# The head of a hybrid decoder layer: x turned tile by tile into eight PSUM banks

**Profiler page.** The page is one execution under the profiler, slowest core; times in us unless marked ns, Lnnn a source line. Parts: engine busy times, 40 slices in busy tenths (PEclk is TensorE's granted clock), DMA queues, the critical chain, the costliest instruction groups (busy, mean ns, idle before and its releaser), DMA issues. The chain is left out here.

```text
span 1794.2 us, 22411 instructions
## 1 busy us (share of the span) xinstructions
PE 1729.9 (96%) x7801; PEld 1275.5 (71%) x7801; DVE 1525.3 (85%) x1242; ACT 1059.9 (59%) x808; POOL 186.0 (10%) x183
## 2 busy tenths in 40 slices
PE   6999989999997999999999999999999999999877
PEld 5888878878864777777777777777777777777546
DVE  3899988957436999999999999999999999999666
ACT  4222222245245777777777777777777777777534
POOL 1000000000011111111112111111111121111000
PEclk9999999999988999999999999999999999999869
DMA  5333322223476799999999999999999999999551
GB/s 164 95 100 99 94 75 66 79 70 99 148 288 234 303 368 370 365 373 371 377 368 360 374 372 365 368 375 367 373 367 368 363 372 367 376 360 342 197 207 47
DMA packets 110726, 485.63 MB, mean 271 GB/s; under 512 B 11496, under 2 KB 20672, under 8 KB 77344
## 3 DMA queue, kind: packets, MB, share of 16 engines
q1 hardware_dynamic: 102304, 464.89, 69.5%
q0 software_dynamic: 8320, 20.23, 3.5%
q10 hardware_dynamic: 64, 0.02, 0.0%
HBM read 477.10 MB, written 16.78 MB: 275 GB/s over the span
## 5 line engine op out<-in xcount | busy, mean ns | idle before, releaser
L1523 DVE TENSOR_TENSOR lo<-wslot,hi 128x2048 fp32r<-128x2048 f32 x256 | 574.5, 2284 | 22.6 <-ACT hi L1014 22.5
L1014 ACT CAST hi<-wslot 128x2048 fp32r<-128x2048 f32 x256 | 489.5, 1914 | 164.7 <-PE banks L734 112.8
L1528 DVE TENSOR_TENSOR lo<-wslot,hi 128x2048 fp32r<-128x2048 f32 x128 | 293.0, 2289 | 46.2 <-ACT hi L1023 46.2
L1023 ACT CAST hi<-wslot 128x2048 fp32r<-128x2048 f32 x128 | 245.2, 1916 | 113.0 <-PE banks L734 79.4
L734 PE MATMUL banks<-hi,xT_hi 128*96 128x512 f32 x896 | 244.6, 395 | 0.1
L734 PE MATMUL banks<-hi,xT_lo 128*96 128x512 f32 x896 | 243.1, 393 | 0.0
L734 PE MATMUL banks<-lo,xT_hi 128*96 128x512 f32 x896 | 243.0, 393 | 0.0
L875 ACT CAST whi<-raw 128x1024 fp32r<-128x1024 f32 x80 | 83.9, 1052 | 266.7 <-DMA raw<-in_w_in 206.4
L734 PEld LDWEIGHTS banks<-hi,xT_hi 128*96 128x96 f32 x896 | 145.3, 162 | 63.5 <-DVE lo L1523 0.9
L734 PEld LDWEIGHTS banks<-lo,xT_hi 128*96 128x96 f32 x896 | 144.9, 162 | 62.5 <-issue 0.2
L734 PEld LDWEIGHTS banks<-hi,xT_lo 128*96 128x96 f32 x896 | 144.6, 161 | 62.2
(11 more groups left out here) (242 smaller groups left out, 2353.4 us busy)
## 6 DMA issues: line engine op xcount, KB each, us to landing
wslot<-in_w_gu SPq DMA_DIRECT2D x256, 1024.0 KB, 6.9
wslot<-in_w_down SPq DMA_DIRECT2D x128, 1024.0 KB, 7.6
raw<-in_w_in SPq DMA_DIRECT2D x40, 512.0 KB, 3.8
raw<-in_w_in SPq DMA_DIRECT2D x32, 256.0 KB, 3.1
yb<-y_rows SPq DMA_DIRECT2D x4, 2048.0 KB, 10.3
raw<-in_w_ret_out SPq DMA_DIRECT2D x8, 512.0 KB, 3.7
raw<-in_w_conv_out SPq DMA_DIRECT2D x8, 512.0 KB, 3.8
raw<-in_w_o SPq DMA_DIRECT2D x8, 512.0 KB, 3.8
```

Of the source, the lines that this page charges most:

```text
L1014: nc.scalar.copy(hi[s % 4][:], wslot[s][:]).then_inc(gu_hi, 1)
L1023: nc.scalar.copy(hi[r][:], wslot[GU_SLOTS + r][:]).then_inc(dn_hi, 1)
L1523: V.tensor_tensor(lo[s][:], wslot[s][:], hi[s % 4][:].bitcast(F32), ALU.subtract).then_inc(gu_lo, 1)
L1528: V.tensor_tensor(lo[GU_SLOTS + r][:], wslot[GU_SLOTS + r][:], hi[r][:].bitcast(F32), ALU.subtract).then_inc(dn_lo, 1)
```

**Old kernel.**

| what | value |
|---|---|
| three runs | 1797.70, 1793.51, 1790.41 us; median 1793.51 |
| the profiled execution, and its span | 1796.06 us; 1794.2 us |
| busy over the span: PE, DVE, ACT, POOL | 1729.9 us (96%), 1525.3 (85%), 1059.9 (59%), 186.0 (10%) |
| granted clock of TensorE, mean | 0.978 of full speed |
| first 45 us: PE busy; DMA share; traffic | 28.60 us; 0.51; 163 GB/s |
| issue of one row load on ScalarE's queue | 0.28 to 0.32 us (the first 0.61) |
| ScalarE, reading the sum of a square | 0.19 us |
| ScalarE, a root of 128x4 | 0.30 us |
| ScalarE, a table load | 1.28 us |
| VectorE, scaling one tile of x | 0.75 us in the page's mean, 2.74 us for the four |

**Computes.**

```python
h = rms_norm(x, g_mix[i])                  # x: (1, 512, 1024)
u = h @ w_in[i]                            # (1024, 8192)
q, k, v, g_ret, glu_a, glu_b, m_ret, m_conv = jnp.split(u, splits, axis=-1)
q, k = rotary(q, pos), rotary(k, pos) * (RET_QK_DIM ** -0.5)
ret = retention_chunkwise(q, k, v)         # 4 heads, chunks of 128 tokens
y_ret = (jax.nn.silu(g_ret) * head_group_norm(ret, ret_gn_w[i])) @ w_ret_out[i]
c = glu_a * jax.nn.sigmoid(glu_b)
c = causal_depthwise_conv(c, w_dw[i], b_dw[i])            # width 31
c = jax.nn.silu(layer_norm(c, conv_ln_w[i], conv_ln_b[i]))
y_conv = c @ w_conv_out[i] + b_conv_out[i]
x = x + (sigmoid(m_ret) * y_ret + sigmoid(m_conv) * y_conv) @ w_o[i]
x = x + moe(rms_norm(x, g_ffn[i]), ...)    # top 4 of 32 experts
x = x + sigmoid(rms_norm(x, g_ple[i]) @ w_ple_gate[i]) * (p[i] @ w_ple_proj[i])
return rms_norm(x, g_final)
```

**Change tried.** The identity is loaded ahead of x. All eight parameter vectors are loaded from ScalarE's queue, and the depthwise weights behind the first chunk's weights, under a semaphore of their own. ScalarE begins with a root of one column, and then takes square and root of each tile of x in turn; VectorE inverts and scales each tile as it comes. TensorE turns each tile of x as soon as it is scaled, its eight channel tiles going to eight banks, and ahead of the last tile it turns the parameters into the free part of bank 7. Chunk 0's first matmul in each bank waits until the bank's h_lo has been made. The depthwise weights are turned into bank 7 behind granule 2 of chunk 0, copied by VectorE ahead of its part of chunk 1, and TensorE waits for that copy before chunk 1. GpSimd issues the loads of the tables once all four tiles of x are scaled. Not shown: three new semaphores, and new counts of the root's semaphore in later stages.

```diff
@@ -368,7 +371,7 @@
 
         w_granules = lambda w: w.rearrange("(s k p) n -> s p k n", k=2, p=P)
         win_g, wret_g, wconv_g, wo_g, wpg_g = map(w_granules, (t.w_in, t.w_ret_out, t.w_conv_out, t.w_o, t.w_ple_gate))
-        PAR_DMAS, TAB_DMAS = 11, 7
+        PAR_DMAS, TAB_DMAS = 9, 7
 
         PAR_ROWS = ((t.g_mix, PR_MIX), (t.ret_gn_w, PR_GN), (t.b_dw, PR_BDW), (t.conv_ln_w, PR_LNW),
                     (t.conv_ln_b, PR_LNB), (t.b_conv_out, PR_BCO), (t.g_ffn, PR_FFN), (t.g_ple, PR_PLE))
@@ -391,6 +394,7 @@
         @block.sync
         def _(sp):
             x_t = t.x.rearrange("(t p) d -> t p d", p=P)
+            sp.dma_start(ident[:], t.ident).then_inc(par_in, 16)
             for i in range(TT):
                 sp.dma_start(x[:, i, :], x_t[i]).then_inc(x_in[i], 16)
 
@@ -414,12 +418,11 @@
                     sp.dma_start(raw[s][:, :, half:NCOL],
                                  win_g[s, :, :, COL_GLU_A + c * half:COL_GLU_A + (c + 1) * half]).then_inc(glu_in[s], 16)
 
-            sp.dma_start(ident[:], t.ident).then_inc(par_in, 16)
-            load_rows(sp, PAR_ROWS[0:1] + PAR_ROWS[5:])
+            glu_chunk(0)
             taps = t.w_dw.rearrange("k (c p) -> (k c) p", p=P)
             for i in range(2):
-                sp.dma_start(rows[0:TAP_ROWS, 1 + i, :], taps[i * TAP_ROWS:(i + 1) * TAP_ROWS]).then_inc(par_in, 16)
-            for c in range(CH_QK):
+                sp.dma_start(rows[0:TAP_ROWS, 1 + i, :], taps[i * TAP_ROWS:(i + 1) * TAP_ROWS]).then_inc(taps_in, 16)
+            for c in range(1, CH_QK):
                 glu_chunk(c)
             with sp.Fori(0, CH_MC - CH_QK) as j:
                 chunk(win_g, j + CH_QK, j * NCOL + COL_Q)
@@ -513,7 +516,7 @@
             sp.wait_ge(out_sem, 16 * TT)
 
 
-        def pe_chunk(pe, c, hi, lo, stationary, ready=None, after=None, which=None, before=None):
+        def pe_chunk(pe, c, hi, lo, stationary, ready=None, after=None, which=None, before=None, emptied=None):
             which = BANK_SET[c] if which is None else which
             before = 4 * SET_TURN[c] if before is None else before
 
@@ -525,6 +528,8 @@
                     if ready:
                         ready(kt)
                     for b in range(4):
+                        if kt == 0 and emptied:
+                            emptied(b)
                         if kt == 0 and not (isinstance(before, int) and before == 0):
                             pe.wait_ge(bank_free[which], before - 3 + b)
                         cols = slice(b * P, (b + 1) * P)
@@ -552,17 +557,30 @@
         @block.tensor
         def _(pe):
             pe.wait_ge(par_in, 16 * PAR_DMAS)
-            nc.tensor.transpose(bank[4][:, 0:64], rows[0:64, 0, :], ident[0:64, 0:64])
-            for i in range(2):
-                tr = nc.tensor.transpose(bank[4][:, 64 + TAP_ROWS * i:64 + TAP_ROWS * (i + 1)],
-                                         rows[0:TAP_ROWS, 1 + i, :], ident[0:TAP_ROWS, 0:TAP_ROWS])
-            tr.then_inc(par_done, 1)
-            pe.wait_ge(par_ready, 1)
-            pe.wait_ge(xn_ready, TT)
-            for ct in range(CT):
-                turn(pe, ct, xn, ct)
-
-            pe_chunk(pe, 0, h_hi, h_lo, True, ready=lambda kt: pe.wait_ge(turned_out, kt + 1))
+            for tt in range(TT):
+                if tt == TT - 1:
+                    nc.tensor.transpose(bank[7][:, 3 * P:3 * P + 64], rows[0:64, 0, :],
+                                        ident[0:64, 0:64]).then_inc(par_done, 1)
+                pe.wait_ge(xn_ready, tt + 1)
+                for ct in range(CT):
+                    if tt == TT - 1 and ct == CT - 1:
+                        pe.wait_ge(par_ready, 1)
+                    tr = nc.tensor.transpose(bank[ct][:, tt * P:(tt + 1) * P], xn[:, tt, ct * P:(ct + 1) * P], ident[:])
+                    if tt == TT - 1:
+                        tr.then_inc(turned, 1)
+
+            def turn_taps(s):
+                if s == 2:
+                    pe.wait_ge(turned_out, CT)
+                    pe.wait_ge(taps_in, 32)
+                    for i in range(2):
+                        tr = nc.tensor.transpose(bank[7][:, TAP_ROWS * i:TAP_ROWS * (i + 1)],
+                                                 rows[0:TAP_ROWS, 1 + i, :], ident[0:TAP_ROWS, 0:TAP_ROWS])
+                    tr.then_inc(taps_done, 1)
+
+            pe_chunk(pe, 0, h_hi, h_lo, True, ready=lambda kt: pe.wait_ge(turned_out, kt + 1), after=turn_taps,
+                     emptied=lambda b: pe.wait_ge(turned_out, b + 1))
+            pe.wait_ge(taps_ready, 1)
             for c in range(1, CH_QK):
                 pe_chunk(pe, c, h_hi, h_lo, True)
 
@@ -845,9 +863,18 @@
 
         @block.scalar
         def _(act):
-            load_rows(act, PAR_ROWS[1:5])
+            load_rows(act, PAR_ROWS)
 
             sq_chain = Chain(act, sq_own)
+
+            act.wait_ge(eps_ready, 1)
+            sq_chain.link(nc.scalar.activation(nmax[:, 0:1], eps, ACT.Sqrt))
+            for tt in range(TT):
+                act.wait_ge(x_in[tt], 16)
+                sq_chain.link(nc.scalar.activation(xn[:, tt, :], x[:, tt, :], ACT.Square,
+                                                   accum_out=ss[:, tt:tt + 1]))
+                nc.scalar.activation(ss[:, tt:tt + 1], ss[:, tt:tt + 1], ACT.Sqrt, bias=eps,
+                                     scale=1.0 / D).then_inc(rms_ready, 1)
 
             def root_mean_squares(first, wait, out):
 
@@ -855,12 +882,9 @@
                     wait(tt)
                     last = sq_chain.mark(nc.scalar.activation(out(tt), x[:, tt, :], ACT.Square,
                                                               accum_out=ss[:, first + tt:first + tt + 1]))
-                act.wait_ge(eps_ready, 1)
                 sq_chain.wait(last)
                 group = ss[:, first:first + TT]
                 nc.scalar.activation(group, group, ACT.Sqrt, bias=eps, scale=1.0 / D).then_inc(rms_ready, 1)
-
-            root_mean_squares(0, lambda tt: act.wait_ge(x_in[tt], 16), lambda tt: xn[:, tt, :])
 
             def hi_part(c, s):
                 act.wait_ge(raw_in[s], 16 * (c + 1))
@@ -876,7 +900,7 @@
 
             def turned_hi_part(i, hi, first, ct):
                 act.wait_ge(turned, i + 1)
-                nc.scalar.activation(hi[:, ct, :], bank[4 + i % 4][:], ACT.Copy,
+                nc.scalar.activation(hi[:, ct, :], bank[i if i < CT else 4 + i % 4][:], ACT.Copy,
                                      scale=col(first, ct)).then_inc(turned_hi, 1)
 
             def sigmoid_tile(c, b, out, done=None):
@@ -1160,6 +1184,7 @@
             nc.gpsimd.memset(cin[:, :, 0:TAPS - 1], 0.0).then_inc(pad_done, 1)
             nc.gpsimd.memset(tok_tab[:, NE:NE + 1], EMPTY).then_inc(pad_done, 1)
             nc.gpsimd.memset(eps, EPS).then_inc(eps_ready, 1)
+            pool.wait_ge(xn_ready, TT)
             pool.dma_start(cst[:, 0:164], t.cst[:, 0:164]).then_inc(tab_in, 16)
             pool.dma_start(tri[:], t.tri).then_inc(tab_in, 16)
             pool.dma_start(rope[:], t.rope.rearrange("p (a t h) -> p a t h", a=4, t=TT)).then_inc(tab_in, 16)
@@ -1257,22 +1282,22 @@
 
             def turned_lo_part(i, hi_count, hi, lo, first, ct):
                 dve.wait_ge(turned_hi, hi_count)
-                V.scalar_tensor_tensor(lo[:, ct, :], bank[4 + i % 4][:], col(first, ct), hi[:, ct, :].bitcast(F32),
+                V.scalar_tensor_tensor(lo[:, ct, :], bank[i if i < CT else 4 + i % 4][:], col(first, ct), hi[:, ct, :].bitcast(F32),
                                        ALU.mult, ALU.subtract).then_inc(turned_out, 1)
 
-            inverse_rms(0, 0, TT)
             for tt in range(TT):
+                inverse_rms(tt, tt, tt + 1)
                 V.tensor_scalar(xn[:, tt, :], x[:, tt, :], ss[:, tt:tt + 1], None, ALU.mult).then_inc(xn_ready, 1)
             dve.wait_ge(par_done, 1)
-            V.tensor_copy(par[:], bank[4][:, 0:64])
-            V.tensor_copy(wdw[:].rearrange("p a r -> p (a r)"),
-                          bank[4][:, 64:64 + 2 * TAP_ROWS]).then_inc(par_ready, 1)
+            V.tensor_copy(par[:], bank[7][:, 3 * P:3 * P + 64]).then_inc(par_ready, 1)
             dve.wait_ge(par_ready, 1)
             lo_part(0, 0)
             for ct in range(CT):
                 turned_lo_part(ct, ct + 1, h_hi, h_lo, PR_MIX, ct)
             for s in range(1, 4):
                 lo_part(0, s)
+            dve.wait_ge(taps_done, 1)
+            V.tensor_copy(wdw[:].rearrange("p a r -> p (a r)"), bank[7][:, 0:2 * TAP_ROWS]).then_inc(taps_ready, 1)
 
             last_tap = {}
             conv_steps = [(pair, kk, ct) for pair in range(4) for kk in range(TAPS) for ct in (2 * pair, 2 * pair + 1)]
@@ -1284,6 +1309,7 @@
                     if kk == 0 and ct % 2 == 0:
                         dve.wait_ge(cin_done, 2 * pair + 2)
                         dve.wait_ge(pad_done, 2)
+                        dve.wait_ge(taps_ready, 1)
                     if kk == 0:
```

(13 more changed lines are left out.)

**Forecast.** TensorE was taken to bound almost all of the kernel, with ScalarE's chain left in the head. Granule 1 at 21.1 us instead of 28.2 gave 7.1 us gained, hence 1786.5 us, range 1782.5 to 1791.0.

**Outcome.** Run time stayed within half a per cent, down by 0.46%.

The changed kernel takes 1785.80 us, the median of 8 runs (1784.61 to 1787.94), against 1793.23 us for the kernel before, the median of 8 runs too. The ratio is 0.9954, 95% interval 0.9945 to 0.9964, which is 6.5 to 9.9 us of 1793.23. The profiled execution took 1787.94 us, the longest of the eight; its span is 1786.1 us, and PE is busy for 1726.3 us of it (97%).

A forecast was written before the change was run, and what follows sets the result against it.

The forecast's parts named there:

- a microsecond gained in the head arrives at the end: Behind the head: TensorE is busy 105.40 us of 105.40, so an earlier start of chunk 0 arrives at the end.
- ScalarE's chain is what is left of the head: Head: ScalarE's table load, roots and squares run until 11.7 us and its rounding of granule 0 until 12.8.
- the turning of the first three tiles: Head: TensorE's turning of the first three tiles of x hides behind the squares; no time was given for it.
- The sum: Head: ScalarE's chain, then VectorE's parts and the h_lo tiles, put granule 1 at 21.1 us instead of 28.2.
- The tables' traffic: Head: after the change the tables no longer share the DMA engines with x; no size was given.
- chunk 1 waits for nothing new: Chunk 1: depthwise weights are turned after granule 2 and copied long before its last matmul; no added wait.
- squares and roots share a table: Head: one table load of 1.28 us serves both; the opposite, eight loads and about 1796 us, was held unlikely.

**Why the prediction was right, and where its steps were not.**

The forecast was 1786.5 us with a gain of 7.1 us, in the range of 1782.5 to 1791.0. Measured were 1785.80 us and a ratio of 0.9954 (0.9945 to 0.9964), 6.5 to 9.9 us less. Size and direction were right; the account of what bounds the new head was not.

**The main cause.** TensorE gets to its matmuls earlier, because it no longer waits for late small loads and because turning overlaps with squares, roots and scaling. Granule 1 of the first chunk of weights, from which on TensorE runs at full pace, begins at 21.78 us instead of 28.39, 6.6 us earlier. It takes both halves of the change. With the loads alone (identity first, depthwise weights late, tables held) it begins at 27.38 us, and the kernel takes 0.9995 of the time before (0.9984 to 1.0005); with the roots, scaling and turning tile by tile alone it begins at 29.55 us, and the ratio is 0.9996 (0.9986 to 1.0005). In the first, turning waits until 15.55 us for the last scaled tile and the copy behind it; in the second, until 15.97 us for the last small load, while the first tile is ready at 6.51. Only with both waits gone can turning begin at 8.70 us. Inside the changed kernel, putting one part back costs this much at granule 1: the tables from the start 4.6 us, a wait for the depthwise weights 2.7 us, one root for all tiles 2.6 us. These overlap and don't add up to the 6.6 us.

**That a microsecond gained in the head arrives at the end.** Right up to 500 us; to the end only within the spread. The gain was 6.21 us at 88 to 94 us, 6.74 us at 395 to 401 us, and TensorE was busy for all of 105.40 us from 44.6 us on, before and after. In every kernel that was run, what it had gained at granule 1 was still there within 1.1 us at the load of the projection weights (wpp, near 500 us). The ends show it more roughly:

| kernel | granule 1 earlier than before by | time less than before by, from the ratio and its interval |
|---|---|---|
| the whole change | 6.6 us | 8.2 us (6.5 to 9.9) |
| the loads alone | 1.0 | 0.9 (-0.9 to 2.9) |
| the tile-by-tile order alone | -1.2 | 0.7 (-0.9 to 2.5) |
| the change, one root for all tiles | 4.0 | 3.9 (2.2 to 5.9) |
| the change, tables from the start | 2.0 | -0.2 (-2.2 to 1.8) |
| the change, parameter rows waited for late | 6.7 | 10.0 (6.6 to 13.5) |
| the change, depthwise weights first | 3.9 | 6.6 (4.5 to 9.0) |

In three rows the gain at granule 1 lies just outside the interval of the time. What comes in between is the routing of tokens to experts, with the same code in all kernels: from the load of wpp to the first weights of the second expert it took 54.0 us before, 53.2 after, 49.8 with the loads alone and 54.0 with the tables at the start. The two profiled spans of before and after differ by 8.1 us, 1.4 more than at 400 us, of which 0.8 lie in that stage; neither is traced to the change. So that the time came within 0.7 us of the forecast is in part luck.

**That ScalarE's chain is what is left of the head.** This step failed. It put the end of the roots at 11.7 us; they ended at 10.93, since each square starts 0.2 us after the start of the root before it, not 0.3. The rounding of granule 0 ended at 11.87 us instead of 12.8. But VectorE's part of it, forecast for 12.8 to 14.1 us, ran from 14.10 to 15.33, as VectorE had first to copy the parameters and for them waited 1.92 us for TensorE. TensorE turned in 32 pieces from 8.70 to 14.82 us, and the parameters behind the 24th. The prediction took the turning of the first three tiles to be hidden behind the squares, at no cost. It missed that these 24 turnings take 4.90 us, at 0.2 us each at first, and that VectorE's part of granule 0 stands behind them. Their start at 8.70 us, when the last parameter row landed, mattered little: with a wait for the identity alone they began at 8.05 us, took 5.36 us, and granule 1 came only 0.13 us earlier. With one root for all tiles ScalarE rounded granule 0 as early as before that edit (10.80 against 10.84 us) and granule 1 was 2.6 us later, which also shows that ScalarE wasn't the limit. Turning the parameters ahead of the tiles, so that the copy could go early, was not run.

**The sum.** It gave 21.1 us for the start of granule 1 against 21.78 measured, and 28.2 for before against 28.39. It had chunk 0 start near 15 us and TensorE then wait at granule 1 for VectorE. Chunk 0 started at 16.13 us, and the wait at granule 1 was about 0.08 us: TensorE's own 24 matmuls ended almost together with VectorE's part. The missed 1.2 us at VectorE's part of granule 0 were in part made up by a shorter stretch of h_lo: 5.35 us instead of 5.68. All five variants with eight banks that were run took 5.35 or 5.36 us for it, and the one with four banks 6.30, so the tiles lying ready in eight banks is the likely cause.

**The tables' traffic, for which the sum had no term.** The prediction named the shared DMA engines and let the squares run without waits, but had no term for the first weights. With the tables at the start, ScalarE could round the first granule of weights only at 16.17 us instead of 10.84, granule 1 began 4.6 us later, at 26.42 us, and the time was 1794.26 us, ratio 1.0001 (0.9990 to 1.0012). About 1.4 us of the 4.6 came from TensorE's clock: after a gap of 4.29 us its first matmuls ran at a granted clock of 0.50. It is the costliest part to put back. The Trainium skill, "DMA: Bandwidth & Descriptors", section "Issuing engines are not separate DMA queues", says that loads started by different engines end up on the same 16 DMA engines and interleave. The traces agree: the tables are issued by GpSimd and the weights by SyncE, and the rounding waited 3.24 us for the weights.

**That chunk 1 waits for nothing new.** Right in the main: VectorE copied the depthwise weights at 33.21 us, long before chunk 1 needed them. The turning itself wasn't free. The gain fell from 6.61 us at granule 1 to 6.21 us at chunk 4, with two turnings of depthwise weights between granules 2 and 3 of chunk 0.

**That squares and roots share a table.** Right: there is one table load of 1.28 us ahead of the four squares and four roots, and none between them. The root of one column at the start brings this about. Before, the first square loaded a table at 2.39 us, and the common root needed another behind the last square, on the way to the scaling:

```profile
11.55 1.28 ACT L861 ACT_TABLE_LOAD   x1
12.85 0.30 ACT L861 ACTIVATE small<-small,cst 128x4 f32<-128x4 f32 x1
```

So 1.28 us of ScalarE's old chain went with the order of its first operations. The prediction had leaned on the final stage; there only the last root follows a square without a load, and the three others each have one, as a sigmoid came in between. The Trainium skill, "ScalarE activation tables: per-element evaluation and per-set limits", section "What a function is on this engine", says that two functions of one set need no switch and that different sets are one table load of 1283 ns apart. The trace agrees with both, with 1.28 us for a load.

**What to carry to other kernels.**

In a head where several independent waits end at nearly the same time, taking one away shows little; put each back into the finished kernel to see its worth, as here 4.6, 2.7 and 2.6 us at granule 1. Ask of every load that is needed late whether it shares the DMA engines with the first weights; here moving the tables behind x was worth more than any other part, though another engine issues them. If squares and roots follow each other, begin with a root: here that saved a table load. And a stage that is said to hide behind another is to be checked for what starts it and for its own pace: here turning was the slowest link, and starting it 0.65 us earlier gained 0.13.

**What the runs showed of the hardware.**

- One gap in TensorE's work cost clock. With the tables at the start, TensorE idled for 4.29 us ahead of chunk 0 and was then granted 0.50, the lower of its two levels (1.2 GHz), from 19.36 to 22.5 us; matmuls began 0.42 us apart instead of 0.23. After the 1.31 us gap of the changed kernel the granted clock stayed at 1.00. The Trainium skill, "TensorE: Matmul & The Clock Gate", section "Part 1: The HAM clock gate", has an idle array fall back to 1.2 GHz; this trace agrees in that gap, but the granted clock reads 1.00 at the first turnings, ahead of which TensorE had been idle for 8 us and more.
- The first turnings on an idle TensorE are slow though the granted clock reads 1.00: 0.42 us from start to end and about 0.21 us apart, later 0.27 and 0.14. How long that lasts differs: 24 turnings took 4.90 us in the changed kernel from 8.70 us on, 5.36 us when they began at 8.05, 5.35 us when they began at 10.88 or at 15.97, 4.27 us when they began at 9.33, and 4.24 us when they began at 11.98. So they took no longer for an earlier start as such, but in the kernel that began at 8.05 most of the 0.65 us was lost this way. What ends the slow pace isn't shown by these runs.
- The routing stage, the same code in all kernels, took between 49.8 and 54.0 us in the profiled executions, with a mean granted clock of 0.86 to 0.93 from 500 to 600 us. These 4.2 us are more than most differences in the head, so effects of about 1 us could be told only in the timelines.
